# Splitting each expert-weight copy in halves over VectorE and ScalarE, and moving the transposition of h behind the first half of gate and up, in an encoder layer with 16 experts

**Profile.** How to read it: one execution, slowest core, us unless ns; L and a number is a source line. 1 busy time by engine, 2 the same in 40 slices (tenths; PEclk the granted TensorE clock), 3 DMA queues, 4 the chain that set the end, 5 groups by cost and what they waited for, 6 DMA issues and landing times.

```text
span 720.1 us, 16094 instructions
## 1 busy us (share of the span) xinstructions
PE 611.8 (85%) x6076; PEld 449.4 (62%) x6076; DVE 396.9 (55%) x646; ACT 300.0 (42%) x560; POOL 77.5 (11%) x66
## 2 busy tenths in 40 slices
PE   3999999779799899999994399999999998879800
PEld 3988886678688788856783256655565654545500
DVE  3988213778845942450485634663726464644358
ACT  5964225397612534450112042643426345334232
POOL 1003500300000510000000610000000000000054
PEclk9999999989979999999997599999999999898955
DMA  9954733211332074174329539899999999999063
GB/s 292 361 119 163 247 117 93 31 60 59 121 97 76 1 245 164 59 245 164 118 87 374 211 102 348 298 399 397 399 398 376 398 397 398 398 396 372 22 229 128
DMA packets 89063, 161.25 MB, mean 224 GB/s; under 512 B 16705, under 2 KB 36289, under 8 KB 89025
## 3 DMA queue, kind: packets, MB, share of 16 engines
q1 hardware_dynamic: 82752, 139.78, 54.4%
q0 software_dynamic: 3776, 13.64, 5.5%
q10 hardware_dynamic: 2496, 7.34, 2.8%
HBM read 147.10 MB, written 13.63 MB: 223 GB/s over the span
## 4 chain that ended last, share of the span: by engine, by line
PE 52%; DVE 13%; SPq 9%; DMA 9%; issue 7%; ACT 7%; DVEq 1%; ACTq 1%; POOL 0%; POOLq 0%
PE psum L1984 10%; PE psum L1669 9%; PE psum L1671 9%; PE psum L1670 9%; SPq L562 9%; PE psum L2007 5%; DMA land<-in_w_up_e 4%; PE psum L1883 2%; PE psum L1867 2%; DVE wring L1100 2%; DMA x_rows<-xres 2%; PE psum L1993 2%; DVE xres L1135 1%; PE psum L1679 1%; DMA scr<-in_wk_mem 1%
## 5 line engine op out<-in xcount | busy, mean ns | idle before, releaser
L1984 PE MATMUL psum<-scr,kvm 128*32 128x256 f32 x2560 | 152.7, 390 | 10.8 <-DVE kvm L1601 9.8
L1984 PEld LDWEIGHTS psum<-scr,kvm 128*32 128x32 f32 x2560 | 81.4, 112 | 65.1 <-issue 17.3
L1100 DVE TENSOR_TENSOR wring<-stage,wring 128x1024 fp32r<-128x1024 f32 x42 | 52.3, 1275 | 94.8 <-ACT wring L695 94.6
L1582 DVE COPY scr<-land 128x2048 f32 x60 | 72.0, 1219 | 30.6 <-DMA land<-in_w_up_e 14.7
L2007 PE MATMUL psum<-scr,qs 128*32 128x256 f32 x1280 | 77.1, 381 | 3.6 <-issue 1.5
L1669 PE MATMUL psum<-actT,wring 128*128 128x512 f32 (+1 forms) x192 | 71.9, 375 | 3.5 <-DVE actT L1151 3.5
L1670 PE MATMUL psum<-actT,wring 128*128 128x512 f32 (+1 forms) x192 | 71.3, 371 | 0.0
L1671 PE MATMUL psum<-actT,wring 128*128 128x512 f32 (+1 forms) x192 | 71.3, 371 | 0.0
L1004 ACT ACTIVATE scr<-land 128x2048 f32 x30 | 57.2, 1907 | 19.8 <-PE psum L1984 10.8
L695 ACT ACTIVATE wring<-stage 128x1024 fp32r<-128x1024 f32 x42 | 42.9, 1061 | 52.6 <-PE psum L1671 36.7
L2007 PEld LDWEIGHTS psum<-scr,qs 128*32 128x32 f32 x1280 | 41.3, 110 | 31.7 <-issue 7.2
(11 more groups left out here) (262 smaller groups left out, 957.6 us busy)
## 6 DMA issues: line engine op xcount, KB each, us to landing
land<-in_w_gate_e SPq DMA_DIRECT2D x60, 512.0 KB, 11.5
land<-in_w_up_e SPq DMA_DIRECT2D x60, 512.0 KB, 11.8
land<-in_w_down_e SPq DMA_DIRECT2D x30, 1024.0 KB, 13.0
stage<-in_w_in SPq DMA_DIRECT2D x10, 512.0 KB, 5.2
moe_rows<-kvm ACTq DMA_DIRECT2D x40, 128.0 KB, 4.9
scr<-in_wk_mem SPq DMA_DIRECT2D x4, 1024.0 KB, 11.9
moe_rows<-qs POOLq DMA_DIRECT2D x8, 512.0 KB, 6.2
stage<-in_wv_mem SPq DMA_DIRECT2D x8, 512.0 KB, 4.5
```

The source lines that it names most:

```text
L1100: eng.tensor_tensor(wring[:, w % RING, 1, s], landed(w, h), wring[:, w % RING, 0, s].bitcast(F32), ALU.subtract).then_inc(w_lo, 1)
L1582: eng.tensor_copy(scr[:, i, :], land[:, bass.ds(((e + 1) & 1) * 6 + i, 1), :] .rearrange("p a n -> p (a n)")).then_inc(w_copied[i], 1)
L1984: i = eng.matmul(psum[j * GW:(j + 1) * GW, 2 + g % 2, 0:CB], xgT[:, k, gx * GW:(gx + 1) * GW], scr[:, k // 2, s:s + CB], start=k == 0, sto ...
```

**Old kernel.**

| what | value |
|---|---|
| median of 3 runs | 724.18 us |
| profiled execution, its own time | 722.2 us |
| span of its trace | 720.1 us |
| PE, DVE, ACT busy | 611.8, 396.9, 300.0 us |
| HBM read, over the whole span | 147.10 MB |
| PE busy from 490 to 510 us | 20.00 us, DMA 398 GB/s |
| h_T of one group (L1993, four matmuls, timeline at 626.27 us) | 0.66 us |
| out_half of one group, timeline at 634.43 us | 0.76 us on ScalarE, 0.86 us on VectorE |
| reading of a mark (L443, timeline of the queues, one piece) | about 0.3 us |

**Computes.**

```python
def _hierarchical_moe(x, w_rg, b_rg, w_re, b_re, w_gate, w_up, w_down):
    ...
    y = jnp.zeros_like(xt)
    for e in range(N_EXPERTS):                       # 16 experts, D_EXPERT = 512
        h = jax.nn.silu(xt @ w_gate[e]) * (xt @ w_up[e])
        y = y + gates[:, e:e + 1] * (h @ w_down[e])
    return y.reshape(B, S, D)
```

**Modification.** Each of the six copies is cut in two: ScalarE copies columns 0 to 1023 of a piece, VectorE columns 1024 to 2047, and each signals a semaphore of its own, on both of which the next load waits. Before, ScalarE copied pieces 0 and 2 whole and VectorE pieces 1, 3, 4 and 5. Both engines now also read the mark anew at each of three places in a group, where one reading was used for all before. On TensorE, h_T(c-1) runs behind the first half of gate and up of group c and no longer ahead of it.

```diff
-            def copy(e, i, read):
+            def copy_half(e, i, read):
 
                 eng.wait_ge(*read)
                 eng.wait_ge(moe_in[i], e * landings(i) + landings(i))
-                eng.activation(scr[:, i, :], land[:, bass.ds(((e + 1) & 1) * 6 + i, 1), :]
-                               .rearrange("p a n -> p (a n)"), ACT.Copy).then_inc(w_copied[i], 1)
+                eng.activation(scr[:, i, 0:1024], land[:, bass.ds(((e + 1) & 1) * 6 + i, 1), 0:1024]
+                               .rearrange("p a n -> p (a n)"), ACT.Copy).then_inc(w_act[i], 1)
...
-            def copies(m, parts, read):
-
+            def copies(c, parts, read):
+                m = mark(eng, c)
                 with eng.If(m >= FIRST):
                     for i in parts:
-                        copy(m & (FIRST - 1), i, read)
+                        copy_half(m & (FIRST - 1), i, read)
...
-                m = mark(eng, c)
-                copies(m, (0,), (gu_half, c))
+                copies(c, (0, 1), (gu_half, c))
                 silu(c - 1, 1 - b)
...
-                copies(m, (2,), (gateup_done, c))
+                copies(c, (2, 3), (gateup_done, c))
                 if g >= 2 or not isinstance(c, int):
-                    nth = 2 * q + (g - 2) // 2
-                    out_half(c - 2, b, nth * 16 if not isinstance(nth, int) or nth > 0 else None)
+                    m = 2 * q + (g - 2) // 2
+                    out_half(c - 2, b, m * 16 if not isinstance(m, int) or m > 0 else None)
+                    copies(c - 1, (4, 5), (down_done, c - 1))
                 evac_h(c - 1)
...
-                eng.tensor_copy(scr[:, i, :], land[:, bass.ds(((e + 1) & 1) * 6 + i, 1), :]
-                                .rearrange("p a n -> p (a n)")).then_inc(w_copied[i], 1)
+                eng.tensor_copy(scr[:, i, 1024:2048], land[:, bass.ds(((e + 1) & 1) * 6 + i, 1), 1024:2048]
+                                .rearrange("p a n -> p (a n)")).then_inc(w_dve[i], 1)
...
                     down(c - 2, g % 2, c - 3 if not isinstance(c, int) or c >= 4 else None)
+                gate_up(c, g, x, 0, [(silu_done, c), (h_ready, c)])
                 h_T(c - 1)
-                gate_up(c, g, x, 0, [(silu_done, c), (h_ready, c)])
                 if g >= 2 or not isinstance(c, int):
```

More of the change, by code:

```diff
@@ L393, in encoder_layer @@
         moe_in = [sem(f"moe_in{i}") for i in range(6)]
-        w_copied = [sem(f"w_copied{i}") for i in range(6)]
+        w_act = [sem(f"w_act{i}") for i in range(6)]
+        w_dve = [sem(f"w_dve{i}") for i in range(6)]
         gu_half = sem("gu_half")
@@ L599, in _ @@
                 for i in range(6):
-                    eng.wait_ge(w_copied[i], place - 1)
+                    eng.wait_ge(w_act[i], place - 1)
+                    eng.wait_ge(w_dve[i], place - 1)
                     next_piece(place, i, e)
@@ L989, in first_expert @@
                 eng.wait_ge(moe_in[i], landings(i))
-                eng.sem_inc(w_copied[i], 1)
+                eng.sem_inc(w_act[i], 1)
             def xgT_half(x, read=None):
@@ L1023, in out_half @@
                 eng.dma_start(rows, moe_o[b * GW:(b + 1) * GW, :]).then_inc(o_stored[b], 16)
-            for i in (0, 2):
+            for i in range(4):
                 first_expert(i)
             xgT_half(0)
+            for i in (4, 5):
+                first_expert(i)
             eng.wait_ge(table_done, 1)
@@ L1066, in _ @@
             out_half(before, 0, stored)
+            copies(last, (4, 5), (down_done, last))
             evac_h(last)
@@ L1568, in first_expert @@
                 eng.wait_ge(moe_in[i], landings(i))
-                eng.sem_inc(w_copied[i], 1)
+                eng.sem_inc(w_dve[i], 1)
             def xgT_half(x, read=None):
@@ L1603, in out_half @@
                 i.then_inc(o_dve, 1)
-            for i in (1, 3):
+            for i in range(4):
                 first_expert(i)
@@ L1614, in _, with copies, dve_group @@
             stored = table(eng, T_STORED, NE * 8 - 16, CG * 8 - 16)
-            def copies(m, parts, read):
+            def copies(c, parts, read):
+                m = mark(eng, c)
                 with eng.If(m >= FIRST):
                     for i in parts:
-                        copy(m & (FIRST - 1), i, read)
-            def dve_group(c, q, g, m_last):
+                        copy_half(m & (FIRST - 1), i, read)
+            def dve_group(c, q, g):
                 b = g % 2
-                m = mark(eng, c)
-                copies(m, (1,), (gu_half, c))
+                copies(c, (0, 1), (gu_half, c))
                 h_mul(c - 1, 1 - b)
@@ L1629, in dve_group @@
                     xgT_half(q * XPB + g // (BODY // XPB), c)
-                copies(m, (3,), (gateup_done, c))
+                copies(c, (2, 3), (gateup_done, c))
                 if g >= 2 or not isinstance(c, int):
-                    nth = 2 * q + (g - 2) // 2
-                    out_half(c - 2, b, nth * 16 if not isinstance(nth, int) or nth > 0 else None)
-                    copies(m_last, (4, 5), (down_done, c - 1))
+                    m = 2 * q + (g - 2) // 2
+                    out_half(c - 2, b, m * 16 if not isinstance(m, int) or m > 0 else None)
+                    copies(c - 1, (4, 5), (down_done, c - 1))
                 evac_h(c - 1)
-                return m
-            m_last = None
             for g in range(1, BODY):
-                m_last = dve_group(g, 0, g, m_last)
+                dve_group(g, 0, g)
             with eng.Fori(1, BODIES) as q:
                 with eng.If(q * BODY < n):
-                    m_last = mark(eng, q * BODY - 1)
                     for g in range(BODY):
-                        m_last = dve_group(q * BODY + g, q, g, m_last)
+                        dve_group(q * BODY + g, q, g)
             h_mul(last, 1)
             out_half(before, 0, stored)
-            copies(mark(eng, last), (4, 5), (down_done, last))
+            copies(last, (4, 5), (down_done, last))
             evac_h(last)
@@ L2015, in _ @@
             for part in range(2):
-                gate_up(0, 0, 0, part, [(w_copied[i], 1) for i in (2 * part, 2 * part + 1)])
+                gate_up(0, 0, 0, part, [(w[i], 1) for w in (w_act, w_dve) for i in (2 * part, 2 * part + 1)])
             for i in (4, 5):
-                eng.wait_ge(w_copied[i], 1)
+                eng.wait_ge(w_act[i], 1)
+                eng.wait_ge(w_dve[i], 1)
             eng.wait_ge(table_done, 1)
```

**After the run.** New time over old: 1.0315, so slower.

The changed kernel took 748.21 us (median of 4 runs, 746.97 to 751.68), the kernel before 723.93 us beside it. The ratio is 1.0315, with an interval of 1.0272 to 1.0358: the change makes the kernel 3.15% slower. The forecast was 723.2 us, within 718 to 728. The changed kernel ran 15 times in all, with a median of 746.49 us (742.37 to 752.31), and the kernel before took 726.44 us (median of 22 runs) beside the first experiments. These two give about 2.8%, an estimate, as they did not run beside each other. So the share of the loss that an experiment brings back is known to some tenths of a percent, no closer.

The account below looks back on a forecast made before the run. TensorE and full-rate loads share the bound; the last weights' landing plus some 20 us of matmuls sets the end. Load gains of 0.5 to 1.5 us and a 0.3 us shorter last wait, against added ScalarE work: about 1 us less, 723.2 us (718 to 728).

Parts of the forecast that it names:

- the prices: Copies of pieces: a half takes at most 1.06 us on ScalarE and about 0.65 us on VectorE.
- strongest way to the other side: One-group experts: ScalarE has about 9 us of work in 6.1 us of TensorE time; 1 to 2 us late, making 729 us.
- in a group of about 6.1 us of TensorE this is off the path, except at one-group experts: Per expert, ScalarE copies 6.4 us instead of 3.8; with two more readings per group on both engines, mostly no TensorE delay.
- two readings a group at 0.3 us each, and off the path: Every group: ScalarE and VectorE each read two more marks, 0.3 us each, without delaying TensorE except at one-group experts.
- gu_half comes 0.66 us sooner, so piece 0 is freed sooner: First half of gate and up: h_T steps behind it, gu_half comes 0.66 us sooner; piece 0 comes free 0.85 us sooner.
- TensorE without a gap until about 600 us: Where the change acts: TensorE has no gap until about 600 us, then late in 470 to 650 idles 5 us in 20.

**Why the prediction was wrong.**

**The main cause.** TensorE waits for what ScalarE and VectorE run in program order at each of the 15 switches to a new expert. In the first group this is the copies of pieces 0 and 1, silu, the product, the copies of 2 and 3, and the output; in the next it is the output, its store, the copies of 4 and 5, and the evacuation of h. The change lengthened this chain in three places. ScalarE got half copies of pieces 4 and 5 (2.00 us) between the store and its evacuation of h; a reading of the mark, 0.6 us, came ahead of the copies on both engines; and h_T went behind gu_half. TensorE's waits for the evacuation of h rose from 1.2 to 15.3 us and those for the product from 2.6 to 12.5 us. With pieces 4 and 5 given back to VectorE alone, and ScalarE's reading for them gone, 2.4 of the 3.15% came back (ratio 1.0076). With the extra readings alone taken out, 1.9% came back (1.0129). With the order of h_T alone put back, the kernel took 747.50 us (1.0268), no clear gain.

**Right: the prices.** The forecast took at most 1.06 us for a half copy on ScalarE and about 0.65 us on VectorE; they took 1.05 and 0.69 us. It named the danger as its strongest way to the other side, silu and the evacuation of h late by 1 to 2 us, and the longest waits were 1.9 and 2.1 us.

**Wrong: "in a group of about 6.1 us of TensorE this is off the path, except at one-group experts".** "This" is ScalarE's added copying and the added readings on both engines. This step failed. It compared an engine's work in a group with TensorE's time for the group. But the work of a switch does not spread over the group; it waits for TensorE's signals and then runs in the order of the program, with each engine waiting for the other. The forecast had no term for what stands ahead of the copies of 4 and 5 on ScalarE: 1.84 us in which its queue issued the store and read the mark. In one switch of the changed kernel ScalarE's evacuation of h ended 4.1 us behind its output, and down stood still for 1.07 us. In the same group of the kernel before, the later of the two evacuations was VectorE's, 2.5 us behind its output, and TensorE had no gap. The delays came at nearly every switch, 13 and 14 times, not at several. The Trainium skill says of these queues (PSUM — Partial Sum Buffer, Engine vs sequencer instructions): "ScalarE/VectorE/GpSimdE queues are strict FIFO." The trace agrees: the evacuation started at 471.40 us, as the two copies ahead of it ended.

**Wrong: two readings a group at 0.3 us each, and off the path.** A reading held back the copy behind it by 0.62 us, as more than the load of the value belongs to it. Alone, the readings cost 0.83% (1.0083), and on top of the halves and the order 1.9%. Either engine's gave about half: the ratio was 1.0195 where only VectorE had them and 1.0218 where only ScalarE had. Without ScalarE's, TensorE waited 9.5 us for the evacuation of h instead of 15.3; without VectorE's, 0.2 us for the evacuation of the output instead of 5.9.

**Wrong: gu_half comes 0.66 us sooner, so piece 0 is freed sooner.** ScalarE's evacuation of h, ahead of the copy in its program, follows h_T and so now comes behind gu_half. With the order changed alone, most of the idle time ahead of the ScalarE copies no longer ended on TensorE (10.8 us before) but in their own queue (12.3 us). TensorE waited 7.3 us for the product instead of 2.6, and the kernel was 0.5% slower (1.0049). In the stretch that was to gain, from 450 to 470 us, the loads fell from 308 to 263 GB/s by the order alone, and to 240 GB/s in the changed kernel.

**Too generous: TensorE without a gap until about 600 us.** In the kernel before it was idle for 2.0 us from 470 to 530 us and for 1.4 us from 530 to 590 us.

**Why the parts cost more together, which is argued and not shown.** The halves with the readings cost 2.68%, alone 0.90 and 0.83%. Each kernel that lost little still had TensorE waiting for landings in pieces of over 3 us (9.8 us in all before; longest 3.3 us with the halves alone, 3.7 us with the readings alone); such a wait can take up delays from earlier. In the changed kernel no wait of TensorE is longer than 2.1 us from 430 us on, and the loads, held back by late copies (138.0 us of waiting instead of 85.8), ran at 325 GB/s in mid-stage. A reserve that hid the first part of each cost fits this; no run tested it by itself. How large the extra is, is less sure than the ratios say. From the first to the last evacuation of h the traces grew by 7.7 us with the halves alone, 9.4 us with the readings alone and 21.6 us with both; TensorE's waits from 430 us on grew by 8.6, 9.4 and 16.1 us, which is no more than the sum. That the order of h_T costs anything inside the changed kernel isn't certain, as the intervals with and without it overlap.

**What to carry to other kernels.**

When work moves between two helper engines, ask at the busiest moment which evacuation stands behind it in program order and what stands ahead of it, and count the chain across both engines from TensorE's signal to its next wait; here an engine that was 44% busy was late 13 times. Put what TensorE waits for ahead of copies that can be late, and keep register loads out of that chain. Moving a signal sooner helps only if nothing in the receiver's queue has moved behind it.

**What the runs showed of the hardware.**

Reading one table value into a register, with the check of its bounds, held the next copy back by 0.62 us on VectorE and 0.64 us on ScalarE, while the load itself took 306 and 282 ns in the median. The branch on the value stood there with and without the reading and is not part of this. Two halves took longer than one whole: 2 x 1048 against 1907 ns on ScalarE (189 ns more) and 2 x 689 against 1219 ns on VectorE (159 ns more). The Trainium skill puts such a price on each instruction that reads SBUF (VectorE: DVE Perf Modes, the section on the TRN2 errata), fixed and not a factor of its size, and these numbers agree with such a price at the two sizes that ran here.
